# The first position's float32 products and the gate rows of a hybrid decoder layer, made in another way

**Trace summary.** One profiled execution on the slowest core, in us unless ns is written; L12 is line 12 of the kernel. 1 busy time (PEld: TensorE's weight loads), 2 busy tenths in 40 slices (PEclk: granted clock), 3 DMA queues, 4 the chain that ended last, 5 costly groups with the idle time before them and its releaser, 6 DMA issues.

```text
span 614.8 us, 12964 instructions; the slowest of 8 cores (611.1 to 614.8 us)
## 1 busy us (share of the span) xinstructions
PE 567.9 (92%) x3284; PEld 283.0 (46%) x3284; DVE 433.4 (71%) x1251; ACT 366.6 (60%) x828; POOL 304.0 (49%) x472
## 2 busy tenths in 40 slices
PE   0466998999999999999999999999999999999995
PEld 0323644544444444444444444444444444444442
DVE  2499545867789666966696776866686669777656
ACT  1621167674677676676667666767666666765343
POOL 2130672545455555655555455555565555544441
PEclk9977799999999999999999999999999999999999
DMA  7999999745556565466666656656555673443204
GB/s 147 280 227 197 161 191 217 216 119 150 129 144 154 97 138 153 132 154 154 156 139 140 159 131 144 123 141 144 141 138 151 154 155 105 120 120 103 70 18 172
DMA packets 105000, 90.47 MB, mean 147 GB/s; under 512 B 87648, under 2 KB 88032, under 8 KB 104672
## 3 DMA queue, kind: packets, MB, share of 16 engines
q1 hardware_dynamic: 101520, 77.05, 49.3%
q0 software_dynamic: 3408, 12.58, 12.9%
HBM read 64.19 MB, written 16.78 MB: 132 GB/s over the span
## 4 chain that ended last, share of the span: by engine, by line
PE 79%; DMA 6%; DVE 4%; issue 4%; ACT 3%; POOL 2%; SPq 1%; DVEq 0%; POOLq 0%; ACTq 0%
PE pr L435 24%; PE pq L435 16%; PE p L435 16%; PE pq L502 15%; DMA stage<-w_ada 3%; DMA xf<-x 2%; PE pr L460 1%; PE p L534 1%; PE p L480 1%; PE p L482 1%; PE p L489 1%; PE p L467 1%; DMA qkT<-qk 1%; SPq L206 1%; DVE w_out_sb L1120 1%
## 5 line engine op out<-in xcount | busy, mean ns | idle before, releaser
L435 PE MATMUL pr<-w_in_sb,hT 128*128 128x512 bf16 x736 | 170.9, 382 | 0.4 <-ACT vh L791 0.4
L435 PE MATMUL p<-w_in_sb,hT 128*128 128x512 bf16 x504 | 118.9, 379 | 0.0
L435 PE MATMUL pq<-w_in_sb,hT 128*128 128x512 bf16 x504 | 114.9, 380 | 0.0
L435 PEld LDWEIGHTS pr<-w_in_sb,hT 128*128 128x128 bf16 x736 | 71.9, 98 | 87.7 <-issue 7.5
L1066 DVE TENSOR_TENSOR tmpz<-pq,gp 128x512 f32<-128x512 f32 x58 | 39.8, 689 | 93.1 <-ACT junk L825 93.0
L502 PE MATMUL pq<-w_out_sb,yT 128*128 128x512 bf16 x464 | 105.0, 379 | 0.0
L770 ACT ACTIVATE hT<-hT,shT,gsT 128x128 bf16<-128x128 bf16 x200 | 79.6, 493 | 0.0
L791 ACT ACTIVATE vh<-pr,lnb,lnr 128x128 f32<-128x128 f32 x120 | 45.1, 457 | 50.6 <-POOL lnb L317 50.6
L435 PEld LDWEIGHTS pq<-w_in_sb,hT 128*128 128x128 bf16 x504 | 48.3, 98 | 52.8 <-issue 1.3
L825 ACT ACTIVATE junk<-pq 128x512 bf16<-128x512 f32 x58 | 34.7, 598 | 62.9 <-PE pq L502 62.7
L502 PEld LDWEIGHTS pq<-w_out_sb,yT 128*128 128x128 bf16 x464 | 45.3, 98 | 54.9 <-issue 1.1
(11 more groups left out here) (170 smaller groups left out, 857.3 us busy)
## 6 DMA issues: line engine op xcount, KB each, us to landing
xf<-x SPq DMA_DIRECT2D x32, 512.0 KB, 5.2
xb<-x SPq DMA_DIRECT2D x29, 512.0 KB, 3.5
out<-xb SPq DMA_DIRECT2D x29, 512.0 KB, 5.4
w_in_sb<-w_in POOLq DMA_DIRECT2D x10, 512.0 KB, 25.0
stage<-w_ada POOLq DMA_DIRECT2D x8, 512.0 KB, 14.3
stage<-w_gate POOLq DMA_DIRECT2D x2, 1024.0 KB, 26.0
xb<-w_qk SPq DMA_DIRECT2D x3, 512.0 KB, 20.9
gp<-w_qk SPq DMA_DIRECT2D x2, 512.0 KB, 31.0
```

Source lines behind the costliest of these rows:

```text
L435: ins = e.matmul(ps, lhsT=hT[c % 3][:, k, :], rhs=w_in[:, group, k, :], start=(k == 0), stop=(k == 7))
```

**Starting point.**

| what | us |
|---|---|
| median of three runs (lowest, highest) | 617.1 (616.38, 619.09) |
| the profiled execution's own time | 616.41 |
| its span, slowest core | 614.8 |
| TensorE matmuls busy, whole span | 567.9 (92%) |
| VectorE, ScalarE, GpSimd busy | 433.4, 366.6, 304.0 |
| 140 to 560 us: TensorE busy | 419.35 of 420 |
| 45 to 55 us: TensorE busy, VectorE busy, granted clock, DMA share | 5.33 of 10, 9.12 of 10, 0.84, 1.02 |
| 55 to 65 us: the same | 9.03 of 10, 7.85 of 10, 0.50, 1.06 |
| 65 to 75 us: the same | 10.00 of 10, 5.28 of 10, 0.75, 1.04 |
| 95 to 125 us: TensorE busy | 26.89 of 30 |

**Reference program.**

```python
mod = jnp.einsum('bd,de->be', jax.nn.silu(c), w_ada) + b_ada
shift, scale, gate = jnp.split(mod, 3, axis=-1)
h = rmsnorm(x, g_pre) * (1.0 + scale[:, None, :]) + shift[:, None, :]
proj = jnp.einsum('bsd,de->bse', h, w_in)
gu, gv, gg, rq, rk, rv, rg = jnp.split(proj, PROJ_SPLITS, axis=-1)   # 512 columns each
y_gmlp = gmlp_branch(gu, gv, gg, gmlp_ln_g, gmlp_ws, gmlp_bs)
y_ret = retention_branch(rq, rk, rv, rg, positions, ret_gn_g)
...
scores = jnp.einsum('bnqhd,bnkhd->bnhqk', q, k) * decay_mask[None, None]   # in the retention branch
intra = jnp.einsum('bnhqk,bnkhe->bnqhe', scores, v)
...
y = rmsnorm(jnp.einsum('bsm,md->bsd', y, w_out), g_post)
return x + gate[:, None, :] * y
```

**Change tried.** The accumulation on VectorE is made for the k half alone; the q half is made on TensorE in each of the eight blocks, as four float32 matmuls with the weights as the stationary operand (`first_q0`). The sum of the k half (`first_k0`) follows the values (rv) of the first three chunks, which follow the last block at once; the score itself follows later on VectorE and TensorE. The gate is written to a small tensor in DRAM at step 4, and loaded from there onto all partitions with two broadcast loads; the diagonal tiles, their matmuls and the copies are left out, and w_gate's columns are permuted on the host so that a partition holds eight neighbours. In step 3 and just ahead of it, some operations of GpSimd, ScalarE and VectorE change places, and the transpose of the fourth chunk's input comes earlier on TensorE. What is cut below is ScalarE's order, waits, semaphore names and layouts.

```diff
+    grow_d = nc.dram_tensor("gate_rows", [NB, D], F32, kind="Internal").ap()
...
         wof = w_out[:].rearrange("p k c -> p (k c)").bitcast(F32)
-        acc = [wof[:, b * 1024:(b + 1) * 1024] for b in range(NB)]
+        acc = [wof[:, b * 512:(b + 1) * 512] for b in range(NB)]
         sel = sb("sel", [128, NB, NB])
...
-        b_v = lambda c: (p2, pq0, p5)[c] if c < N0 else p5
+        b_v = lambda c: (p4, p2, pq0)[c] if c < N0 else p5
...
+                if s == 4:
+                    e.wait_ge(s_["dve_gT"], 2)
+                    e.dma_start(out=grow_d.rearrange("b (p k) -> p b k", k=8), in_=gT[:]).then_inc(d_["gs"], 16)
+                    e.wait_ge(d_["gs"], 16)
+                    for b in range(NB):
+                        load(gp[b][:], grow_d[b:b + 1, :].to_broadcast([128, D]), "gp")
...
             rs(4)
-            rs(5)
             for s in range(N0, G - 1):
                 g, c = s - 1, s - LO
                 lnr_(s)
+                if s == N0:
+                    rs(5)
                 ln(s)
-                if s + 3 < G:
-                    rs(s + 3)
-                rot(s)
-                gnr_(g)
+                if s == N0:
+                    gnr_(g)
+                    rot(s)
+                    rs(6)
+                else:
+                    if s + 3 < G:
+                        rs(s + 3)
+                    rot(s)
+                    gnr_(g)
                 if 0 <= c:
                     zr_(c)
                 yr(g)
...
-            def first_q0k0():
+            def first_q0(k):
+                e.wait_ge(d_[f"wq{k}"], 16)
+                e.wait_ge(s_["dve_lq"], k + 1)
+                for j in range(4):
+                    e.matmul(p7[:, 2 * j:2 * j + 2], lhsT=wq_stage[k][:, j * 128:(j + 1) * 128], rhs=Lq[:, k, :],
+                             start=(k == 0 and j == 0), stop=False)
+
+            def first_k0():
                 e.wait_ge(s_["dve_acc"], 16)
                 for b in range(NB):
-                    for j in range(8):
-                        ins = e.matmul(p7[:, 2 * j:2 * j + 2], lhsT=acc[b][:, j * 128:(j + 1) * 128], rhs=sel[:, b, :],
-                                       start=(b == 0 and j == 0), stop=(b == NB - 1 and j == 7))
+                    for j in range(4):
+                        ins = e.matmul(p7[:, 8 + 2 * j:10 + 2 * j], lhsT=acc[b][:, j * 128:(j + 1) * 128], rhs=sel[:, b, :],
+                                       start=False, stop=(b == NB - 1 and j == 3))
                 ins.then_inc(s_["pe_q0"], 1)
...
             for k in range(8):
+                first_q0(k)
                 first_qk(k)
                 if k + 2 < 8:
                     ada(k + 2)
...
-            first_q0k0()
+            e.wait_ge(d_["w_rv"], 32)
+            e.wait_ge(s_["dve_gs"], 16)
+            project(b_v(0), 0, O_RV, "pe_v")
             e.wait_ge(s_["dve_rot"], 1)
-            e.wait_ge(d_["w_rv"], 32)
-            project(b_v(0), 0, O_RV, "pe_v")
+            project(b_v(1), 1, O_RV, "pe_v")
+            qk_transpose(0)
             e.wait_ge(s_["dve_rot"], 2)
-            project(b_v(1), 1, O_RV, "pe_v")
-            e.wait_ge(s_["dve_s4"], 1)
-            e.matmul(p7[:, 16:24], lhsT=ones_f[:], rhs=qk0[:], start=True, stop=True).then_inc(s_["pe_s4"], 1)
-            qk_transpose(0)
-            e.wait_ge(s_["dve_rot"], 3)
             project(b_v(2), 2, O_RV, "pe_v")
             scores(0)
             kv(0)
-            e.wait_ge(s_["dve_vp"], 1)
+            first_k0()
+            e.wait_ge(s_["dve_msk"], 1)
+            qk_transpose(1)
+            e.wait_ge(s_["dve_vp"], 2)
             e.wait_ge(d_["w_gv"], 32)
             project(b_gv(0), 0, O_GV, "pe_gv")
+            e.wait_ge(s_["dve_s4"], 1)
+            e.matmul(p7[:, 16:24], lhsT=ones_f[:], rhs=qk0[:], start=True, stop=True).then_inc(s_["pe_s4"], 1)
+            scores(1)
             o_(0)
-            qk_transpose(1)
-            e.wait_ge(s_["dve_vp"], 2)
+            e.wait_ge(s_["dve_rot"], 3)
             project(b_gv(1), 1, O_GV, "pe_gv")
...
+            e.wait_ge(s_["dve_T"], 2)
+            x_transpose(3)
...
-            def gate_rows(half, n):
-
-                e.wait_ge(s_["dve_diag"], n)
-                if half == 1:
-                    e.wait_ge(s_["dve_gp"], n - 1)
-                e.matmul(p6, lhsT=ones_f[:], rhs=diag[half], start=True, stop=True).then_inc(s_["pe_gb"], 1)
...
-                if s in (4, 8):
-                    e.wait_ge(s_["dve_yg"], s)
-                    gate_rows(0, s // 2 - 1)
                 e.wait_ge(s_["dve_msk"], g + 1)
                 project(b_gg(s), s, O_GG, "pe_gg")
                 e.wait_ge(s_["act_vh"], s + 1)
                 project(b_rg(s), s, O_RG, "pe_rg")
-                if s in (4, 8):
-                    gate_rows(1, s // 2)
                 if c >= 0:
                     e.wait_ge(s_["dve_rot"], s + 1)
                     if c == 0:
                         e.wait_ge(d_["w_o"], 16)
                         e.wait_ge(s_["act_wo"], 4)
                     out(c)
-                if s in (4, 8):
-                    e.wait_ge(s_["dve_gp"], s // 2)
...
-                if g >= 1:
+                if g == 1:
+                    e.wait_ge(s_["pe_sc"], 1)
+                elif g > 1:
...
-                        e.tensor_scalar(out=acc[b], in0=wq_stage[k], scalar1=Lq[:, k, b:b + 1], scalar2=None, op0=ALU.mult).then_inc(s_["dve_acc"], 1)
+                        e.tensor_scalar(out=acc[b], in0=wq_stage[k][:, 512:1024], scalar1=Lq[:, k, b:b + 1], scalar2=None, op0=ALU.mult).then_inc(s_["dve_acc"], 1)
                     else:
                         e.wait_ge(s_["dve_acc"], NB * k + b - 1)
-                        e.scalar_tensor_tensor(out=acc[b], in0=wq_stage[k], scalar=Lq[:, k, b:b + 1], in1=acc[b],
+                        e.scalar_tensor_tensor(out=acc[b], in0=wq_stage[k][:, 512:1024], scalar=Lq[:, k, b:b + 1], in1=acc[b],
                                                op0=ALU.mult, op1=ALU.add).then_inc(s_["dve_acc"], 1)
...
-            e.wait_ge(s_["pe_q0"], 1)
-            e.tensor_copy(out=U[:], in_=p7[:, 0:8]).then_inc(s_["dve_q0"], 1)
-            e.wait_ge(s_["dve_q0"], 1)
-            e.tensor_tensor(out=qk0[:], in0=p7[:, 8:16], in1=U[:], op=ALU.mult).then_inc(s_["dve_s4"], 1)
             rot_cos(2)
             rot_sin(2)
-            e.wait_ge(s_["pe_s4"], 1)
-            e.tensor_tensor(out=s4[:], in0=p7[:, 16:24].rearrange("p (h b) -> p h b", b=NB),
-                            in1=cpk[:, C_GI:C_GI + 4].unsqueeze(2).to_broadcast([128, 4, NB]), op=ALU.mult).then_inc(s_["dve_s4"], 1)
             vp_(0)
             vp_(1)
             vp_(2)
             e.wait_ge(s_["dve_ws"], 1)
             mask(0)
             state(0)
+            e.wait_ge(s_["pe_q0"], 1)
+            e.tensor_copy(out=U[:], in_=p7[:, 0:8]).then_inc(s_["dve_q0"], 1)
+            e.wait_ge(s_["dve_q0"], 1)
+            e.tensor_tensor(out=qk0[:], in0=p7[:, 8:16], in1=U[:], op=ALU.mult).then_inc(s_["dve_s4"], 1)
+            e.wait_ge(s_["pe_s4"], 1)
+            e.tensor_tensor(out=s4[:], in0=p7[:, 16:24].rearrange("p (h b) -> p h b", b=NB),
+                            in1=cpk[:, C_GI:C_GI + 4].unsqueeze(2).to_broadcast([128, 4, NB]), op=ALU.mult).then_inc(s_["dve_s4"], 1)
+            first_scores(0)
             gv_stats(0)
...
-            def diagonals(b):
-                if b > 0:
-                    e.wait_ge(s_["pe_gb"], 2 * b)
-                for half in range(2):
-                    e.tensor_tensor(out=h4(diag[half]), in0=identf[:].unsqueeze(1).to_broadcast([128, 4, 128]),
-                                    in1=gT[:, half * 4:(half + 1) * 4, b].unsqueeze(2).to_broadcast([128, 4, 128]),
-                                    op=ALU.mult).then_inc(s_["dve_diag"], 1)
-
-            def gate_copy(b, half):
-                e.wait_ge(s_["pe_gb"], 2 * b + half + 1)
-                e.tensor_copy(out=gp[b][:, half * 512:(half + 1) * 512], in_=p6).then_inc(s_["dve_gp"], 1)
...
-                if s == 6:
-                    diagonals(1)
-                if s in (4, 8):
-                    gate_copy(s // 4 - 1, 0)
-                    gate_copy(s // 4 - 1, 1)
+                if s == N0:
+                    rt(6)
                 if s % 4 == 3 and s // 4 + 1 < G // 4:
                     table(s // 4 + 1)
                 if 0 <= c:
                     if c == 0:
-                        e.wait_ge(s_["dve_gp"], 2)
+                        e.wait_ge(d_["gp"], 16 * NB)
```

More of the change, by code:

```diff
@@ L31 @@
 SEMS = (
-    "pe_ada pe_s0 pe_q0 pe_s4 pe_xT pe_gv pe_k pe_v pe_yT pe_rg pe_gg pe_qkT pe_z pe_sc pe_mix pe_kv pe_u pe_o pe_gate pe_gb "
+    "pe_ada pe_s0 pe_q0 pe_s4 pe_xT pe_gv pe_k pe_v pe_yT pe_rg pe_gg pe_qkT pe_z pe_sc pe_mix pe_kv pe_u pe_o pe_gate "
     "act_c act_sin act_cos act_sq act_xs act_hT act_on act_vh act_yT act_rg act_gg act_qkT act_z act_sb act_wo act_cast "
```

(68 more changed lines are left out.)

**Estimate beforehand.** It took TensorE as the bound from 140 us, and VectorE and w_ada's arrival as pacing the eight blocks. The sum was 617.1 - 4 - 1 - 4 + 4.5, about 612.5 us, range 607.5 to 617.0.

**Outcome.** Slower: a run takes 0.7% more time than it did.

The changed kernel takes 621.95 us (median of five runs, 620.22 to 622.54) against 617.1 us. The ratio is 1.007, with a 95% interval of 1.0053 to 1.0087. Its profiled execution took 620.22 us; the spans of its cores are 613.5 to 618.7 us, those of before 611.1 to 614.8.

What follows compares the result with a forecast made beforehand.

Steps and rivals of the forecast that it cites:

- The gate is nearly neutral: Gate through DRAM at step 4: four matmuls saved, 4 us in all, against 4 to 5 us lost waiting.
- The queue's later transposes slip too: DMA queue behind the gate's store: later transposes delayed, counted with VectorE's wait for gp as 4 to 5 us back.
- The start of rv: After the eight blocks: rv can begin near 59 us instead of 65.5, if its weights are there.
- That leaves about 4 us: Ahead of rv: 6.96 us leave the chain, the k half brings back 1.7 to 3.5, leaving about 4 us.
- 1 us more by the new order around step 3: Around step 3: the new order may win 1 us of the 3 that TensorE idles there.
- Four microseconds of gate-row matmuls saved: Gate on TensorE: the four gate-row matmuls left out cost about 1 us each, 4 us in all.
- The way to the other side: Half-clock float32 matmuls pace blocks, rv no earlier, gp wait 7 us: about 621 us; slower by over 0.5%, chance 0.13.

**Why the prediction was wrong.**

It forecast 612.5 us, faster; measured was 621.95, slower. The main cause is the gate's way through DRAM, put behind a late load in the one DMA queue: made alone in the kernel before, it takes 1.16% more time (0.92 to 1.4%); put at the end of step 3 instead, with all of the change kept, the kernel takes 0.5% less time than before.

Two terms of the sum were off. The gate's part was forecast to cost 0.5 us in balance; alone it costs 1.16%, that is 7.2 us, and the changed kernel takes 0.8%, that is 5.0 us, longer than the same kernel with the gate rows by matmuls. The work ahead of the gate was forecast to gain 5 us; with the gate rows by matmuls the kernel is 0.1%, that is 0.7 us, faster than before.

- **"The gate is nearly neutral": the step that failed.** It set four matmuls of about 1 us, saved, against 4 to 5 us of a late gp and late transposes. Measured from the first output projection to the end, the changed kernel is 7.0 us longer, although two of the four matmuls fell out of that stretch; so the wait and what follows it cost about 9 us. From the load that holds up the queue to gp the forecast had 8.5 us (132.0 to 140.5 us); the trace has 11.6 us to its first use (128.36 to 139.96 us). The store took 3.4 us, not 2, for which no row of the kernel before stood, and the loads took 6.7 us, not 5.2. That gp was forecast for 140.5 us and used at 139.96 is luck: the load came 3.6 us earlier than before, and the chain behind it took 3.1 us longer than forecast. In the kernel before the first use came 3.7 us after that load; the 7.9 us between 3.7 and 11.6 are about the 7.6 us of TensorE's wait. And the clock was left out: behind the wait the granted clock was 0.52, and eight matmuls took 3.62 us instead of 1.89.
- **The queue's later transposes slip too: right, and not to be added.** Chunk 4's transposed queries and keys landed 8.7 us after their issue, behind four loads of 512 KB, and TensorE's wait was recorded as theirs. With the transposes put ahead of the store a wait of 5.4 to 8.4 us stood at the next product that needs VectorE, and the time was 0.6% above before. Both hang on the one place in the queue.
- **The start of rv, the first three chunks' values, near 59 us: right.** Measured were 58.77 us on the slowest core, where it waited for its weights for a microsecond, and 58.65 on the mean (59.7 to 60.0 in four other kernels with this part of the change).
- **"That leaves about 4 us" of the earlier rv: mis-sized.** The gain was counted on the slowest core, whose rv started at 65.5 us; the mean of the cores was at 63.2, and in the changed kernel the landing of the weights set the start on most cores. With the gate rows by matmuls again, the rest of the change gave 0.1% (from 0.2% faster to no difference). There the lead at rv was 3.2 us and at the gate's first matmul 1.4 us. Between the two stand the k half's matmuls (1.95 us) and a new wait: TensorE stood 1.7 to 2.9 us on three of the eight cores (with the gate rows by matmuls on four) for a copy that ScalarE makes behind a scaling, which waits for GpSimd. With the copy put first, that wait was gone, the lead at the gate's matmul 3.1 us, and the time 0.36% under before (0.2 to 0.52%).
- **1 us more by the new order around step 3: came.** From 95 to 125 us TensorE idled 3.2 us before and 1.5 us after the change on the mean of the cores (1.8 us with the gate rows by matmuls). No run has the new order alone.
- **Four microseconds of gate-row matmuls saved: plausible, seen in part.** With the gate through DRAM in its early place the kernel takes 0.39% less, about 2.4 us (2.0 us by the medians), than with the matmuls. TensorE's wait for the transposes of 2.1 to 4.2 us on seven cores (0 to 2.0 us with the matmuls) can account for the rest, which no run shows by itself.
- **The way to the other side, 621 us: its number was met, half of its mechanism not.** It had the added float32 matmuls at half clock as the pace of the blocks, so that rv starts no earlier, and a wait of 7 us for gp. The wait came. The first half came for a while, and cost little: on the slowest core two late blocks ran at half clock, with TensorE busy all through, in 4.7 and 4.2 us (from 46.22 and 50.91 us on). But over the blocks, from 25 to 58 us, the granted clock was 0.84 to 1.00 on the eight cores, against 0.69 to 0.84 before the change, when TensorE was less busy there, and on seven cores the last block ended 0.6 to 4.1 us before the weights of rv came.

**What to carry to other kernels.**

A store that is read back is a chain in its queue: what holds up its issue, the store, the wait, the loads, and all that stands behind them. Put it where its data become ready, not where they are used. Count its end and the first use from the same point, the issue that holds it up: a lead won earlier can move both. Price a long idle stretch of TensorE with the half-clock matmuls behind it. Read a lead on all cores, and in more than one execution, since neither the slowest core nor one trace is typical.

**What the runs showed of the hardware.**

- A store of 8 KB in runs of 32 bytes to DRAM took 2.3 to 6.5 us from issue to landing on the eight cores of the four kernels that have it, while a 94.5 KB load took 2.1 us at the start of the kernel before. The Trainium skill, "DMA: Bandwidth & Descriptors", section "Anatomy of one DMA — SWDGE (gpsimd) path", gives a fixed cost of about 2.0 us for a DMA from GpSimd and warns of a long delay to its completion when it writes to HBM. The store here was issued by SyncE, not GpSimd, and took 3.4 us on the slowest core of the changed kernel; no run here shows which part of it is the completion.
- The transposes of one chunk landed 3.5 to 3.9 us after issue when they went ahead of the gate's store, 5.1 to 8.2 us behind three loads of x in the kernel before, and 7.8 to 9.0 us behind the gate's loads and two of x in the changed kernel.
- Idle stretches of TensorE of 2.1 to 2.9 us, in the kernel with the store put early, were followed by the 2.4 GHz level on five cores and by the 1.2 GHz level on one; one of 4.2 us was followed by 1.2 GHz, and so were all those of 6.0 to 8.1 us in the changed kernel.
- More float32 work on TensorE in the blocks came with a higher granted clock there: eight of these instructions took 1.03 us at the 2.4 GHz level and 1.84 us at 1.2 GHz.
